# Convolution stage of a hybrid diffusion layer: where TensorE makes a unit's synthesis and the turn of z

## What was changed

In `step`, the turn of z of unit u moves from behind the second projection of unit u + 1 to behind the first, and the synthesis of unit u - 1 from behind the first projection to behind the second:

```diff
             def step(u, s, first=False):
                 project(u + 1, 1 - s, 0, None if first else u - 1)
+                turn(u, s)
+                project(u + 1, 1 - s, 1, u)
                 if not first:
                     synthesise(u - 1)
-                project(u + 1, 1 - s, 1, u)
-                turn(u, s)
                 project(u + 1, 1 - s, 2, u)
                 analyse(u)
```

## What the kernel has to compute

```python
def _hyena_seq(hx0, hx1, hv, conv_w, conv_b, filt, bias):
    u = _short_conv(jnp.concatenate([hx0, hx1, hv], axis=-1), conv_w, conv_b)
    x0, x1, v = jnp.split(u.astype(jnp.float32), 3, axis=-1)
    hf, hb = _hyena_filters(u.shape[1], *filt)
    z = v * x1
    z = _bidir_longconv(z, hf, hb) + bias.astype(jnp.float32) * z
    return (x0 * z).astype(hx0.dtype)
```

## The kernel as it stood

| | us |
|---|---|
| three runs | 2921.86, 2933.60, 2931.98 |
| median | 2931.98 |
| profiled execution | 2925.54 |
| its span | 2923.7 |
| TensorE busy (matmul) | 2650.3, 91% of the span |
| VectorE busy | 1439.3, 49% |
| ScalarE busy | 939.6, 32% |
| mean granted clock of TensorE | 0.975 of full speed |

### One profiled run, no edit

The page is one execution under the profiler, slowest core; times in us unless marked ns, Lnnn a source line. Parts: engine busy times, 40 slices in busy tenths (PEclk is TensorE's granted clock), DMA queues, the critical chain, the costliest instruction groups (busy, mean ns, idle before and its releaser), DMA issues. The chain is left out here.

```text
span 2923.7 us, 40789 instructions
## 1 busy us (share of the span) xinstructions
PE 2650.3 (91%) x15885; PEld 1942.7 (66%) x15885; DVE 1439.3 (49%) x2691; ACT 939.6 (32%) x1617; POOL 0.2 (0%) x4
## 2 busy tenths in 40 slices
PE   6998999989999997999988879899899988988887
PEld 3887866667787775555444649877778886544444
DVE  6677745567455766111111677555555555222222
ACT  5222255543344432111100253455534452110000
POOL 0000000000000000000000000000000000000000
PEclk9999999999999998999999989999999998999999
DMA  6334411043211451899999423321223147999998
GB/s 267 152 144 157 177 65 65 29 152 143 73 58 58 173 193 76 332 427 428 428 423 427 194 87 115 134 87 57 94 101 116 67 151 309 410 428 429 429 427 347
DMA packets 58236, 616.02 MB, mean 211 GB/s; under 512 B 7726, under 2 KB 9712, under 8 KB 11120
## 3 DMA queue, kind: packets, MB, share of 16 engines
q1 hardware_dynamic: 57584, 613.91, 52.5%
q10 hardware_dynamic: 512, 0.25, 0.0%
HBM read 613.08 MB, written 1.05 MB: 210 GB/s over the span
## 5 line engine op out<-in xcount | busy, mean ns | idle before, releaser
L191 PE MATMUL ps<-rounded,rounded 128*128 128x256 f32 (+1 forms) x1856 | 633.0, 341 | 39.0 <-DVE rounded L182 14.7
L192 PE MATMUL ps<-rounded,rounded 128*128 128x256 f32 (+1 forms) x1856 | 623.0, 336 | 0.0
L193 PE MATMUL ps<-rounded,rounded 128*128 128x256 f32 (+1 forms) x1856 | 622.8, 336 | 0.0
L182 DVE TENSOR_TENSOR rounded<-low_arena,rounded 128x1024 fp32r<-128x1024 f32 (+2 forms) x348 | 371.5, 1091 | 237.4 <-ACT rounded L178 233.1
L191 PEld LDWEIGHTS ps<-rounded,rounded 128*128 128x128 f32 x1856 | 355.8, 192 | 83.1 <-issue 21.2
L192 PEld LDWEIGHTS ps<-rounded,rounded 128*128 128x128 f32 x1856 | 356.2, 192 | 34.7 <-issue 0.5
L193 PEld LDWEIGHTS ps<-rounded,rounded 128*128 128x128 f32 x1856 | 355.6, 192 | 35.3
L178 ACT ACTIVATE rounded<-low_arena 128x1024 fp32r<-128x1024 f32 (+3 forms) x344 | 313.8, 951 | 178.9 <-PE ps L193 109.7
L167 PE MATMUL ps<-high_arena 128*128 128x256 f32 (+3 forms) x1072 | 260.2, 395 | 27.0 <-DVE high_arena L658 13.1
L2337 PE MATMUL ps<-high_arena,low_arena 128*64 128x256 f32 x2240 | 254.7, 385 | 26.6 <-DMA high_arena<-in_e_w 14.9
L2379 PE MATMUL ps<-high_arena,low_arena 128*64 128x256 f32 x2048 | 235.1, 385 | 37.9 <-DMA high_arena<-in_e_w 30.0
(11 more groups left out here) (475 smaller groups left out, 2915.4 us busy)
## 6 DMA issues: line engine op xcount, KB each, us to landing
high_arena<-in_e_w SPq DMA_DIRECT2D x191, 2048.0 KB, 20.1
low_arena<-in_d_wm SPq DMA_DIRECT2D x48, 1024.0 KB, 4.8
low_arena<-in_d_wml SPq DMA_DIRECT2D x32, 1024.0 KB, 4.9
low_arena<-in_d_wh SPq DMA_DIRECT2D x16, 1536.0 KB, 6.6
high_arena<-in_d_modlater SPq DMA_DIRECT2D x24, 1024.0 KB, 4.9
low_arena<-in_d_wa SPq DMA_DIRECT2D x16, 1536.0 KB, 6.6
low_arena<-in_d_modlater SPq DMA_DIRECT2D x16, 1024.0 KB, 6.8
low_arena<-in_d_wo SPq DMA_DIRECT2D x8, 1024.0 KB, 5.1
```

The costliest lines, as they stand in the source:

```text
L182: return v.tensor_tensor(lo, raw, hi.bitcast(F32), ALU.subtract)
L191: pe.matmul(out, l_hi, r_hi, start=(k == 0), stop=False)
L192: pe.matmul(out, l_lo, r_hi, start=False, stop=False)
L193: last = pe.matmul(out, l_hi, r_lo, start=False, stop=(k == n - 1))
```

## Measured

The kernel now needs 0.81% more time.

The changed kernel took 2955.46 us (median of 6 runs, 2946.21 to 2961.13), the kernel before 2931.10 (6 runs). The ratio is 1.0081, 95% interval 1.0068 to 1.0094: 0.8% slower, 24.4 us between the medians. The forecast was 2956.0, by 24.0 us more.

What follows compares the result with a forecast made beforehand. TensorE was taken to bound layer 0 and be nearly full in layer 1. Layer 0 waits 5.2, layer 1 waits 11.3 and clock 7.5 sum to 24.0 us; 2931.98 + 24.0 = 2956.0 us, range near 2940 to 2966.

Steps and rivals of the forecast that it cites:

- The turn costs 0.: Both layers, tighter in layer 1: z is ready 1.2 us before the earlier turn needs it, so the move costs 0.
- The copy of z behind the descaling decides.: ScalarE's list: the copy waits behind the descaling, delaying the analysis 1.04 us a step in layer 0, 2.67 in layer 1.
- Layer 0, 5.2 us.: Layer 0, steps 1 to 5: the analysis waits 1.04 us each for the copy of z, 5.2 us in all.
- Layer 1, 11.3 us for the waits.: Layer 1: 13.4 us of waits for the copy, plus 0.4 in step 6, less 2.5 gained: 11.3 us lost.
- The wait for the mixing: Layer 1, before the synthesis: TensorE's wait for VectorE's mixing goes with the later synthesis, gaining 2.5 us.
- Layer 1, 7.5 us for the clock.: Layer 1: TensorE's clock falls behind each of five new gaps of some 2.5 us, 1.5 us each, 7.5 us.
- The rival in which the clock holds in layer 1: Layer 1: the waits come without clock falls, 16.5 us slower in all, 2948.5 us; chance 0.20.
- The rival with falls in layer 0 too: Layer 0: its gaps of 1.0 us also cost the clock, another 7.5 us, 2963.5 us; chance 0.07.
- The one-layer case: Only one layer pays, the waits being shorter than read: loss 5 to 13 us, about 2941 us; chance 0.13.
- the not-slower case: Both layers: the chain behind the descaling keeps out of the way, only the 2.5 us gain is left, 2929.5; chance 0.05.

Runs made afterwards that it cites:

- the filled loop: Changed kernel plus four unused matmuls ahead of the analysis in steps 1 to 5 of layer 1: 1.0040 against the kernel before; with layer 1's change alone, 1.0034.

## Review

### Why the prediction was right

*The turn costs 0.* Right: alone it moved no loop by more than 0.15 us.

*The copy of z behind the descaling decides.* Right in mechanism: the waits before the analysis are released by L881 in both layers, the synthesis alone brings them, and moving the copy takes them away.

*Layer 0, 5.2 us.* The loop grew by 6.55: steps 1 to 5 by 1.16 to 1.40 us each, step 6 by 0.10. The chain was as worked out (3.75 + 6.20). What the sum left out is the time from the copy's end to the first matmul, 148.54 to 148.67, so that the analysis came 10.08 us behind the synthesis, 1.16 later than before and not 1.04; and the analysis behind the wait ran 3.72 instead of 3.61 us.

*Layer 1, 11.3 us for the waits.* Measured with the clock held: 11.0. From synthesis to analysis it took 7.21 us in the step shown above, where the chain was worked out as 7.27. The wait for the mixing is gone from the loop, as forecast.

*Layer 1, 7.5 us for the clock.* The forecast was five falls of 1.5 us. Four happened, and they cost 6.4 us by the filled loop, 1.6 each. In four profiles (the change, the synthesis alone, layer 1 alone twice) 16 of 20 gaps cost the clock, each time all but one. The forecast took each such gap to cost it because two gaps of the earlier trace rows did, and the gaps of layer 0 to cost nothing because one of 1.90 us had not. That came out, but three gaps of one execution could not carry it, as the last section shows.

*The sum.* 6.55 + 11.0 + 6.4 = 23.9 against 24.0: the term of layer 0 was 1.3 us too small, that of the clock 1.1 too large and that of the waits in layer 1 0.3 too large. That the errors cancel to 0.1 us is luck; what is confirmed is the mechanism, and each term to 1.3 us. The rival in which the clock holds in layer 1 is refuted for this kernel: in 16 of 20 cases gaps of 2.03 to 2.65 us, with dense work on both sides, took the clock down to 0.57 to 0.68 over the 4 us behind them. The rule of the Trainium skill (TensorE: Matmul & The Clock Gate, "HAM oscillation — how this bites in real kernels") names only longer gaps as harmful; read as a promise that shorter ones do no harm, as that rival read it, it does not hold here. The rival without falls would have been 17.6 by the measured terms. The rival with falls in layer 0 too did not come: the clock in that loop is 1.00, in the changed kernel and in the three experiments with the same waits there. The one-layer case and the not-slower case fell with the runs of one layer each.

### What to carry to other kernels

In a software pipeline over engines with fixed lists, moving an instruction on one engine changes the distance to every instruction that waits for it through another engine's list; take the list of that engine, find what stands behind the released instruction, and compare its time with the work left on the mover. A wait on TensorE can cost twice, once by its length and once by the clock behind it: here gaps of 2.0 to 2.7 us cost 1.6 us of clock on top in 16 of 20 cases, and gaps of 0.8 to 1.1 us cost none. Where such a gap can't be closed, a few spare matmuls in it may pay (6.4 us in layer 1 here).

### What had not been expected

One gap in five left the clock alone, and not the shortest. Gaps of 2.03 and 2.04 us cost it in all four profiles; those that didn't were 2.45, 2.46, 2.62 and 2.45 us long, the fourth gap in three profiles and the third in one. Behind each of the first three gaps a step with a fall took 16.6 to 16.8 us, and one without a fall (in the filled kernels, and once without filling) 15.0 to 15.2.

The same gap can also go either way from one execution to the next. In the kernel before, two gaps of 1.90 us in another stage left the clock alone; in the changed kernel's trace the same two, which the change doesn't touch, cost it. And the gap of 2.63 us that cost it in the earlier trace rows left it alone there. The row of the first gap before, with the clock behind it, then the same gap in the changed kernel, then the gap of 2.63 us in the changed kernel:

```profile
857.25 0.92 PE L167 MATMUL ps<-high_arena 128*128 128x257 f32 x3 [1.90 <-DVE high_arena L2202]
857.20:861.20 4.00, 3.95 (x18) 3.48 (x19) 1.36 (x3) 0.00 (x0) 0.00 (x0) 1.00 0.00 0
```

```profile
865.36 1.22 PE L167 MATMUL ps<-high_arena 128*128 128x257 f32 x3 [1.89 <-DVE high_arena L2202]
865.30:869.30 4.00, 3.94 (x10) 3.18 (x11) 1.36 (x4) 0.00 (x0) 0.00 (x0) 0.57 0.00 0
...
2433.76 0.36 PE L191 MATMUL ps<-rounded,rounded 128*128 128x256 f32 x1 [2.63 <-DVE rounded L182]
2433.70:2437.70 4.00, 3.94 (x33) 3.97 (x34) 2.81 (x8) 3.98 (x8) 0.00 (x0) 1.00 0.76 262
```

Over the eleven traces of this case the two gaps of 1.90 us cost the clock in 16 of 22 cases, and the one of 2.63 us in 3 of 11. So among gaps of about 2 us the length alone does not decide, and one instance of a gap in one trace is no threshold. What decides stays open.
